# High halves straight from the residual, and squares summed one chunk behind, after the post norms of a two-block model

## The chip, the cores and the metric

The kernel runs on one core of one Trainium2 chip, in one launch. The metric is the device time of an execution in microseconds. The kernel before took 1923.91 us (median of 3 runs, 1922.42 to 1925.71). The profiled execution is a further one.

## The reference, cut to what matters

Two transformer blocks run one after the other on a sequence of 512 tokens with 1024 features, all in float32. Block one mixes by attention and a state space model, then has a feed-forward part. Block two mixes by a convolution and retention, then has a gated feed-forward part and a last gated addition. Every sublayer has the form

```python
y = x * rsqrt(mean(x * x) + EPS) * w          # rmsnorm
h = h + rmsnorm(mixed, norm_mix_post_w)       # "post1"
f = rmsnorm(h, norm_ffn_pre_w)                # "fpre1"
f = square(relu(f @ w_up)) @ w_down
h = h + rmsnorm(f, norm_ffn_post_w)           # "fpost1"; then "pre2", mixing, "post2", "fpre2", ...
x = x + rmsnorm(f, ffn_post_norm)             # "fpost2"
e = sigmoid(x @ w_ple_gate) * (p @ w_ple_proj)
```

So a post norm is added to the residual, and the next pre norm is taken of that sum. At three places (post1 with fpre1, fpost1 with pre2, post2 with fpre2) a matrix product of the pre-normed residual follows at once. At a fourth (fpost2) the product takes the residual itself.

## The kernel before, in words

**Layout.** Features lie on the 128 partitions, in 8 chunks of 128, and the 512 tokens lie along the free axis: `xs` (the residual), `y_u`, `u_hi` and `u_lo` are 128 x 8 x 512. An exact float32 product is made of three fast matmuls (`exact`, L337 to L342): the weight tile and the input are each split into a rounded high half and the rest, and high x high, high x low and low x high are added up in PSUM.

**Weights.** SP loads 512 KB slots into a ring of four (L295 to L302). ScalarE rounds a slot to its high half (`split`, L785), GpSimd makes the low half in two instructions (L314), TensorE waits for that (`lo_done`). ScalarE's split of a slot three ahead (`ahead`) stands in ScalarE's instruction stream, between the other work of that stream.

**The pre norm is pulled through the product.** Behind a post norm the kernel does not wait for the statistics of the new residual. It multiplies the residual by the norm's weight alone, splits that, and starts the product; the factor 1/rms of a token is multiplied into the product's outputs later. `unit_pair` (L357) does the first two output units chunk by chunk: for each of the 8 chunks it waits for `u_ready` and issues six matmuls, three into bank 0 and three into bank 1.

**The statistics.** ScalarE squares a chunk of `xs` into one of two buffers `sq` (`square`, L798), and TensorE adds it over the partitions with a float32 matmul of ones (`stat_chunk`, L370). The buffer is free again when that matmul is done, so the square of chunk c waits for the sum of chunk c-2. After the eighth, VectorE takes the means (`means`, L1312), ScalarE the root (`stat_root`, L804), VectorE a reciprocal with one Newton step and a diagonal matrix (`factors`, L1332 to L1361), and TensorE spreads it over the partitions (`stat_broadcast`, L385). For pre2 and fpre2 this broadcast stands in TensorE's stream directly behind the unit pair (L675, L741); VectorE copies it (`keep_scale`, L1787) and scales the outputs with it. For fpre1 there is no broadcast: VectorE only keeps the means (L1795 to L1797) before it starts on the outputs (L1811).

**Order around the change.** Each engine has one stream, written by hand; an instruction that waits holds up all behind it. VectorE in `post_norm`: `stt` of chunk c (`y_u` times weight times broadcast, L1405), the addition of chunk c-1 to `xs` (L1402), then `behind(c - 1)`, which is the weighting of a chunk into `tmp` (L1766) and, one chunk later, the low half `tmp - u_hi` (L1770). ScalarE: the square of chunk c (L802), then the rounding of `tmp` of chunk c-1 into `u_hi` (L1118). TensorE: ahead of the chunks 0 to 3 of the unit pair two `stat_chunk` each (`early_stats`, L390), and none ahead of the chunks 4 to 7. `y_u` lies in the same memory as `u_hi` and `u_lo`; chunk c of it is last read by the addition of chunk c.

**fpost2.** Its post norm has no `behind`. While VectorE works on it, TensorE makes a small product (`ple_proj`, L761) whose eight outputs ScalarE copies out of PSUM (L1283). After those, ScalarE's stream has the eight roundings of `xs` into `u_hi` (L1286). VectorE's stream has all eight additions and then the eight low halves (L2022). The product that follows is `ple_gate`; its first eviction on ScalarE is a Tanh (L1296).

Of the kernel before, what the change touches and what calls it, by code (L numbers as in the profile page):

```python
# [7 lines left out]
F32 = mybir.dt.float32  # L8
F32R = mybir.dt.float32r
ALU = mybir.AluOpType  # L10
# [120 lines left out]
def block_program(nc, weights, x, p, vectors, constants, att_tables, ret_tables, acs_dram, out):  # L131
# [150 lines left out]
    with block:  # L282
# [51 lines left out]
        def _(pe):  # L334
# [55 lines left out]
            def early_stats(name):  # L390

                q, _ = STATS[name]

                def beside(c):
                    if c < C8 // 2:
                        stat_chunk(q + 2 * c, 2 * c, C8)
                        stat_chunk(q + 2 * c + 1, 2 * c + 1, C8)
                return beside
# [263 lines left out]
            unit_pair(Turn("ffn"), u_hi, u_lo, u_ready, 8, early_stats("fpre1"))  # L662
            ffn_turn(0)
# [10 lines left out]
            unit_pair(turn, u_hi, u_lo, u_ready, 16, early_stats("pre2"))  # L674
            stat_broadcast(STATS["pre2"][1])  # L675
# [64 lines left out]
            unit_pair(Turn("swiglu"), u_hi, u_lo, u_ready, 24, early_stats("fpre2"))  # L740
            stat_broadcast(STATS["fpre2"][1])  # L741
# [34 lines left out]
        def _(act):  # L776
# [335 lines left out]
            def squares_and_scaled(name, first_x, n0):  # L1112

                q, _ = STATS[name]

                def round_scaled(c):
                    act.wait_ge(n_ready, n0 + c + 1)
                    af(u_hi[:, c, :], tmp[:, c % 2, :], ACT.Copy).then_inc(u_hi_ready, 1)  # L1118

                for c in range(C8):  # L1120
                    act.wait_ge(x_ready, first_x + c + 1)
                    square(q + c, c, xs[:, c, :])
                    if c:
                        round_scaled(c - 1)
                round_scaled(C8 - 1)

            squares_and_scaled("fpre1", 0, 8)
# [41 lines left out]
            squares_and_scaled("pre2", 8, 16)  # L1169
# [83 lines left out]
            squares_and_scaled("fpre2", 16, 24)  # L1253
# [52 lines left out]
        def _(dve):  # L1306
# [80 lines left out]
            def post_norm(name, y, eps=EPS, done=x_ready, after=None, input_var=None, behind=lambda c: None,  # L1387
                          skip=()):

                if after:  # L1390
                    for c in range(C8):
                        sum_squares(STATS[name][0], c)
                    dve.wait_ge(out_free[0], OUT0[after][0] + 1)
                    dve.wait_ge(out_free[1], OUT0[after][1] + 1)
                stat(name, eps=eps, input_var=input_var)
                if name == "post1":
                    dve.wait_ge(sem("x_back"), 16)
                first = ("post1", "fpost1", "post2", "fpost2", "ple").index(name) * C8

                def add(c):  # L1400
                    dve.wait_ge(sem("y_scaled"), first + c + 1)
                    tt(xs[:, c, :], xs[:, c, :], y[:, c, :], ALU.add).then_inc(done, 1)  # L1402

                for c in range(C8):
                    stt(out=y[:, c, :], in0=y[:, c, :], scalar=v(name, c), in1=rb[:], op0=ALU.mult, op1=ALU.mult)\  # L1405
                        .then_inc(sem("y_scaled"), 1)
                    if c and (c - 1) not in skip:
                        add(c - 1)
                        behind(c - 1)
                if C8 - 1 not in skip:  # L1410
                    add(C8 - 1)
                    behind(C8 - 1)
# [346 lines left out]
            def scaling(name, first_x, n0):  # L1759


                def scale(c):
                    dve.wait_ge(x_ready, first_x + c + 1)
                    if c >= 2:
                        dve.wait_ge(u_ready, n0 + c - 1)
                    ts(tmp[:, c % 2, :], xs[:, c, :], v(name, c), None, ALU.mult).then_inc(n_ready, 1)  # L1766

                def rest(c):
                    dve.wait_ge(u_hi_ready, n0 + c + 1)
                    tt(u_lo[:, c, :], tmp[:, c % 2, :], u_hi[:, c, :].bitcast(F32), ALU.subtract)\  # L1770
                        .then_inc(u_ready, 1)

                def behind(c):
                    if 1 <= c:
                        scale(c - 1)
                    if 2 <= c:
                        rest(c - 2)
                    if c == C8 - 1:
                        scale(c)
                        rest(c - 1)  # L1780
                        rest(c)
                return behind
# [11 lines left out]
            post_norm("post1", y_u, eps=4 * EPS, after="ffn", behind=scaling("fpre1", 0, 8))  # L1794
# [34 lines left out]
            post_norm("fpost1", ffn_acc, input_var=tiny[:, 56:60], behind=scaling("pre2", 8, 16))  # L1829
# [167 lines left out]
            post_norm("post2", y_u, after="swiglu", behind=scaling("fpre2", 16, 24))  # L1997
# [20 lines left out]
            post_norm("fpost2", y_u, after="ple_proj")  # L2018

            for c in range(C8):  # L2020
                dve.wait_ge(u_hi_ready, 32 + c + 1)
                tt(u_lo[:, c, :], xs[:, c, :], u_hi[:, c, :].bitcast(F32), ALU.subtract).then_inc(u_ready, 1)  # L2022
            for c in range(C8):
# [170 lines left out]
```

## Time and profile before

| | us |
|---|---|
| median of 3 runs (lowest, highest) | 1923.91 (1922.42, 1925.71) |
| the profiled execution's own time | 1922.82 |
| its span, first to last instruction | 1920.9 |
| PE busy (TensorE matmuls) | 1824.6 (95%) |
| PEld busy (TensorE weight loads) | 1434.5 (75%) |
| DVE busy (VectorE) | 870.9 (45%) |
| POOL busy (GpSimd) | 773.4 (40%) |
| ACT busy (ScalarE) | 749.2 (39%) |
| mean granted clock of TensorE | 0.985 |

PE, PEld, DVE, ACT, POOL and SP name the engines; a q behind the name is its sequencer. Times in a trace count from the first instruction. "L1402" is a line of the kernel before. A timeline row gives start, duration, engine, line, operation, output and inputs; xN joins N instructions in a row, and their one duration runs from the first start to the last end. In brackets stands how long the engine had been idle and what released it. Matmul ends are modelled, so their starts are the better measure. A granted clock of 1.00 is 2.4 GHz, 0.50 is 1.2 GHz.

### The profile page before, as it was taken

To read this page: it belongs to the slowest core of one execution; us is meant where nothing else is said; L and a number is where in the kernel's file an instruction comes from. 1 tells how busy PE (TensorE), PEld (TensorE's weight loads), DVE (VectorE), ACT (ScalarE), POOL (GpSimd) and SP (SyncE) were. 2 spreads that over 40 slices of the span, in tenths; PEclk is the share of its full clock that TensorE was granted. 3 is DMA by queue.
4 is the path that set the end of the run, shared out by engine and by line. 5 is a ranking of instruction groups with operands and counts; after the bars stand their busy time and mean duration, and the time that the engine had idled before them with its cause. 6 is when DMAs were issued, how large, how long until landed. Compare 5 with 4: busy or idle time off the path is not lost.

```text
span 1920.9 us, 24210 instructions
## 1 busy us (share of the span) xinstructions
PE 1824.6 (95%) x8390; PEld 1434.5 (75%) x8390; DVE 870.9 (45%) x1677; ACT 749.2 (39%) x1204; POOL 773.4 (40%) x586
## 2 busy tenths in 40 slices
PE   6999999999999999899999999978888999999987
PEld 4777788888888887588888885755465888888865
DVE  5545554777764112521111228999736333320043
ACT  4444555655564222432222333222234333332242
POOL 3323344333334554244444442533131544544532
PEclk9999999999999999999999999989989999999998
DMA  5222243333324232233223331212011333333321
GB/s 175 77 79 60 73 121 110 99 99 98 105 85 139 91 99 88 88 110 92 99 95 98 97 96 48 88 44 66 22 56 44 101 98 98 94 103 104 105 66 44
DMA packets 46639, 170.49 MB, mean 89 GB/s; under 512 B 5184, under 2 KB 5312, under 8 KB 46304
## 3 DMA queue, kind: packets, MB, share of 16 engines
q1 hardware_dynamic: 43776, 156.77, 26.1%
q10 hardware_dynamic: 2784, 12.65, 1.9%
q8 instruction: 52, 0.85, 0.2%
q14 instruction: 27, 0.22, 0.0%
HBM read 167.24 MB, written 2.16 MB: 88 GB/s over the span
## 4 chain that ended last, share of the span: by engine, by line
PE 82%; DVE 12%; issue 3%; DVEq 1%; ACT 1%; DMA 0%; SPq 0%; POOLq 0%; POOL 0%; ACTq 0%
PE bank L340 25%; PE bank L342 24%; PE bank L341 24%; DVE cv_odd L1862 2%; DVE cv L1862 2%; DVE xs L1402 1%; PE bank L451 1%; PE bank L596 1%; DVE diag L1360 1%; PE bank L460 1%; PE bank L473 1%; PE bank L378 1%; DVE y_u L1405 1%; PE bank L388 1%; PE bank L600 1%
## 5 line engine op out<-in xcount | busy, mean ns | idle before, releaser
L314 POOL TENSOR_TENSOR w_lo<-raw,w_hi 128x512 fp32r<-128x512 f32 x578 | 766.6, 1347 | 1116.1 <-ACT w_hi L785 1115.9
L340 PE MATMUL bank<-u_hi,w_hi 128*128 128x512 f32 x1528 | 612.1, 401 | 12.2 <-DVE glu L1838 4.3
L342 PE MATMUL bank<-u_hi,w_lo 128*128 128x512 f32 x1528 | 596.4, 390 | 0.0
L341 PE MATMUL bank<-u_lo,w_hi 128*128 128x512 f32 x1528 | 595.9, 390 | 0.0
L785 ACT ACTIVATE w_hi<-raw 128x1024 fp32r<-128x1024 f32 x289 | 304.1, 1053 | 252.3 <-PE bank L342 249.9
L340 PEld LDWEIGHTS bank<-u_hi,w_hi 128*128 128x128 f32 x1528 | 287.8, 188 | 80.8 <-issue 18.0
L342 PEld LDWEIGHTS bank<-u_hi,w_lo 128*128 128x128 f32 x1528 | 287.5, 188 | 61.7
L341 PEld LDWEIGHTS bank<-u_lo,w_hi 128*128 128x128 f32 x1528 | 288.0, 189 | 60.7 <-issue 3.3
L340 PE MATMUL bank<-v_hi,w_hi 128*128 128x512 f32 x320 | 126.7, 396 | 0.6 <-ACT y_u L824 0.6
L342 PE MATMUL bank<-v_hi,w_lo 128*128 128x512 f32 x320 | 125.7, 393 | 0.0
L341 PE MATMUL bank<-v_lo,w_hi 128*128 128x512 f32 x320 | 124.7, 390 | 0.0
L1330 DVE TENSOR_TENSOR diag<-diag,sq 128x512 f32<-128x512 f32 x36 | 24.8, 690 | 144.3 <-ACT sq L802 143.5
L1819 DVE TENSOR_TENSOR ffn_acc<-ffn_acc,bank 128x512 f32<-128x512 f32 x32 | 22.1, 689 | 142.5 <-PE bank L342 142.5
L1545 DVE SCALAR_TENSOR_TENSOR post<-bank,vec,post 128x511 f32<-128x511 f32 (+2 forms) x96 | 71.8, 748 | 27.8 <-ACT post L898 22.5
L1811 DVE SCALAR_TENSOR_TENSOR tmp<-bank,tmp 128x512 f32<-128x512 f32 x32 | 22.1, 691 | 136.2 <-ACT tmp L1144 136.2
L342 PEld LDWEIGHTS bank<-v_hi,w_lo 128*128 128x128 f32 x320 | 60.1, 188 | 14.1
L341 PEld LDWEIGHTS bank<-v_lo,w_hi 128*128 128x128 f32 x320 | 60.1, 188 | 13.7 <-issue 0.2
L340 PEld LDWEIGHTS bank<-v_hi,w_hi 128*128 128x128 f32 x320 | 60.2, 188 | 13.5 <-issue 1.2
L340 PE MATMUL bank<-h_hi,w_hi 128*128 128x512 f32 x176 | 69.4, 394 | 0.0
L342 PE MATMUL bank<-h_hi,w_lo 128*128 128x512 f32 x176 | 69.0, 392 | 0.0
L341 PE MATMUL bank<-h_lo,w_hi 128*128 128x512 f32 x176 | 68.3, 388 | 0.0
L898 ACT ACTIVATE post<-bank,vec 128x512 f32<-128x512 f32 x32 | 24.9, 778 | 95.5 <-PE bank L342 94.8
(274 smaller groups left out, 2258.5 us busy)
## 6 DMA issues: line engine op xcount, KB each, us to landing
raw<-weights SPq DMA_DIRECT2D x289, 512.0 KB, 3.6
bc<-acs ACTq DMA_DIRECT2D x16, 512.0 KB, 3.8
xs<-x SPq DMA_DIRECT2D x4, 512.0 KB, 5.2
xs<-x ACTq DMA_DIRECT2D x1, 2048.0 KB, 8.0
out<-xs SPq DMA_DIRECT2D x8, 256.0 KB, 2.0
rt<-ret_tables ACTq DMA_DIRECT2D x1, 1536.0 KB, 6.1
dist<-att_tables SPq DMA_DIRECT2D x1, 512.0 KB, 10.5
p_raw<-p ACTq DMA_DIRECT2D x1, 512.0 KB, 7.0
```

The source lines that it names most:

```text
L314: return nc.gpsimd.tensor_tensor(w_lo[:, slot, w], raw[:, slot, w], w_hi[:, slot, w].bitcast(F32), ALU.subtract)
L340: mm(dst, w_hi[:, slot, w], hi, start=first, stop=False)
L341: mm(dst, w_hi[:, slot, w], lo, start=False, stop=False)
L342: return mm(dst, w_lo[:, slot, w], hi, start=False, stop=last)
L378: mm(ps[4][:], ones, cst[:, 0:T], start=True, stop=True)
L785: af(w_hi[:, slot, :], raw[:, slot, :], ACT.Copy).then_inc(hi_done, 1)
L898: af(post[:, 4 * (g % 2) + j, :], ps[job.bank][:], ACT.Identity, scale=vec[:, at + CONV4 - 1:at + CONV4], bias=vec[:, at + CONV4:at + CONV ...
L1330: tt(diag[:], diag[:], sq[:, c % 2, :], ALU.add).then_inc(sq_used, 1)
L1545: last = stt(out=post[:, now, back:T], in0=ps[job.bank][:, 0:T - back], scalar=vec[:, tap:tap + 1], in1=post[:, now, back:T], op0=ALU.mult ...
L1811: stt(out=tmp[:, j % 2, :], in0=ps[j % 2][:], scalar=0.0, in1=tmp[:, j % 2, :], op0=ALU.max, op1=ALU.mult).then_inc(out_free[j % 2], 1)
L1819: tt(ffn_acc[:, j, :], ffn_acc[:, j, :], ps[j % 2][:], ALU.add).then_inc(out_free[j % 2], 1)
L1862: return stt(out=acc, in0=cat31[:, i, t:t + T], scalar=w, in1=acc, op0=ALU.mult, op1=ALU.add)
```

## The change

- **ScalarE** no longer rounds a weighted copy that VectorE made. When chunk c of the residual is ready it writes `u_hi` with one instruction, rounded from `xs` times the weight (Identity with a per-partition scale), and squares the chunk after that.
- **VectorE** no longer weights into `tmp`. The low half is one `scalar_tensor_tensor`: `xs` times weight minus `u_hi`. In `post_norm` with a `behind`, the order for chunk c is: scale `y_u` of chunk c, low half of chunk c-1, addition of chunk c. Without a `behind` the order stays.
- **TensorE** sums the squares of chunk c-1 ahead of chunk c of the unit pair, and those of chunk 7 behind the pair.
- **fpost2** now has a `behind`: the low halves of the plain residual (`plain_rest`) stand between the additions, and not after them.

```diff
 def beside(c):                                  # early_stats, TensorE
-    if c < C8 // 2:
-        stat_chunk(q + 2 * c, 2 * c, C8)
-        stat_chunk(q + 2 * c + 1, 2 * c + 1, C8)
+    if c:
+        stat_chunk(q + c - 1, c - 1, C8)
...
 unit_pair(turn, u_hi, u_lo, u_ready, 16, early_stats("pre2"))     # likewise fpre1, fpre2
+stat_chunk(STATS["pre2"][0] + C8 - 1, C8 - 1, C8)
 stat_broadcast(STATS["pre2"][1])
...
-def squares_and_scaled(name, first_x, n0):      # ScalarE
+def squares_and_scaled(name, first_x):
     q, _ = STATS[name]
-    def round_scaled(c):
-        act.wait_ge(n_ready, n0 + c + 1)
-        af(u_hi[:, c, :], tmp[:, c % 2, :], ACT.Copy).then_inc(u_hi_ready, 1)
     for c in range(C8):
         act.wait_ge(x_ready, first_x + c + 1)
+        af(u_hi[:, c, :], xs[:, c, :], ACT.Identity, scale=v(name, c)).then_inc(u_hi_ready, 1)
         square(q + c, c, xs[:, c, :])
-        if c:
-            round_scaled(c - 1)
-    round_scaled(C8 - 1)
...
 for c in range(C8):                             # post_norm, VectorE
     stt(out=y[:, c, :], in0=y[:, c, :], scalar=v(name, c), in1=rb[:], op0=ALU.mult, op1=ALU.mult)\
         .then_inc(sem("y_scaled"), 1)
-    if c and (c - 1) not in skip:
+    if behind:
+        if c:
+            behind(c - 1)
+        add(c)
+    elif c and (c - 1) not in skip:
         add(c - 1)
-        behind(c - 1)
-if C8 - 1 not in skip:
+if behind:
+    behind(C8 - 1)
+elif C8 - 1 not in skip:
     add(C8 - 1)
-    behind(C8 - 1)
...
-def scaling(name, first_x, n0):                 # VectorE; scale(c) and its schedule are gone
+def scaling(name, n0):
     def rest(c):
         dve.wait_ge(u_hi_ready, n0 + c + 1)
-        tt(u_lo[:, c, :], tmp[:, c % 2, :], u_hi[:, c, :].bitcast(F32), ALU.subtract).then_inc(u_ready, 1)
+        stt(out=u_lo[:, c, :], in0=xs[:, c, :], scalar=v(name, c), in1=u_hi[:, c, :].bitcast(F32),
+            op0=ALU.mult, op1=ALU.subtract).then_inc(u_ready, 1)
+    return rest
...
-post_norm("fpost2", y_u, after="ple_proj")
-for c in range(C8):
+def plain_rest(c):
     dve.wait_ge(u_hi_ready, 32 + c + 1)
     tt(u_lo[:, c, :], xs[:, c, :], u_hi[:, c, :].bitcast(F32), ALU.subtract).then_inc(u_ready, 1)
+post_norm("fpost2", y_u, after="ple_proj", behind=plain_rest)
```

## Rows read from the trace of the kernel before

**Rows 1.** The page: the chain that ended last, share of the span by engine.
```profile
PE 82%; DVE 12%; issue 3%; DVEq 1%; ACT 1%; DMA 0%; SPq 0%; POOLq 0%; POOL 0%; ACTq 0%
```

**Rows 2.** Chain of waits from post1 into the first product: start, us, what.
```profile
787.21 1.41 DVE y_u L1405 x2
...
803.49 1.12 PE bank L373 x2
...
811.43 0.70 DVE tmp L1811
...
812.27 0.47 PE bank L340
```

**Rows 3.** Timeline of VectorE in post1, from one addition to the next round.
```profile
795.97 0.68 DVE L1402 TENSOR_TENSOR xs<-xs,y_u 128x512 f32<-128x512 f32 x1
796.57 0.48 DVE L1766 TENSOR_SCALAR tmp<-xs,vec 128x512 f32<-128x512 f32 x1
...
797.57 0.74 DVE L1405 SCALAR_TENSOR_TENSOR y_u<-y_u,vec,bank 128x512 f32<-128x512 f32 x1
```

**Rows 4.** ScalarE's group with Identity: count, busy us, mean ns, idle before.
```profile
L898 ACT ACTIVATE post<-bank,vec 128x512 f32<-128x512 f32 x32 | 24.9, 778 | 95.5 <-PE bank L342 94.8
```

**Rows 5.** Timeline of TensorE: two sums of squares between two chunks.
```profile
794.68 1.88 PE L373 MATMUL bank<-sq,cst 128*128 128x512 f32 x4
...
796.63 0.40 PE L341 MATMUL bank<-u_lo,w_hi 128*128 128x512 f32 x1
796.86 0.40 PE L342 MATMUL bank<-u_hi,w_lo 128*128 128x512 f32 x1
```

**Rows 6.** Timeline of post1: sum over partitions, means, broadcast.
```profile
781.36 1.13 PE L383 MATMUL bank<-diag,cst 128*128 128x512 f32 x2 [1.41 <-DVE diag L1330]
...
782.70 0.29 DVE L1315 CUSTOM_DVE_ANT_0 diag<-bank,cst 128x128 f32<-128x128 f32 x1
...
783.55 0.08 DVE L1315 DVE_READ_ACCUMULATOR2_ANT tiny<- 128x1 f32 x1
...
786.04 1.13 PE L388 MATMUL bank<-diag,cst 128*128 128x512 f32 x2 [0.98 <-DVE diag L1360]
```

**Rows 7.** Timeline of fpost1 and pre2.
```profile
1160.38 1.40 DVE L1405 SCALAR_TENSOR_TENSOR ffn_acc<-ffn_acc,vec,bank 128x512 f32<-128x512 f32 x2 [1.22 <-PE bank L388]
...
1178.84 0.28 DVE L1315 CUSTOM_DVE_ANT_0 diag<-bank,cst 128x128 f32<-128x128 f32 x1
...
1181.04 2.54 POOL L314 TENSOR_TENSOR w_lo<-raw,w_hi 128x512 fp32r<-128x512 f32 x2 [31.04 <-ACT w_hi L785]
...
1181.26 2.79 DVE L1360 TENSOR_SCALAR diag<-cst,tiny 128x128 f32<-128x128 f32 x4
...
1184.46 1.02 PE L388 MATMUL bank<-diag,cst 128*128 128x512 f32 x2
```

**Rows 8.** Timeline of post2 and fpre2.
```profile
1458.79 1.41 DVE L1405 SCALAR_TENSOR_TENSOR y_u<-y_u,vec,bank 128x512 f32<-128x512 f32 x2 [1.22 <-PE bank L388]
...
1482.89 1.02 PE L388 MATMUL bank<-diag,cst 128*128 128x512 f32 x2
```

**Rows 9.** Busy time behind pre2, 1184 to 1262, by engine: sum, and mean of a 6 us stretch.
```profile
sum 78.00, PE 66.22 PEld 52.19 DVE 74.38 ACT 21.78 POOL 38.23; mean PE 5.09 PEld 4.01 DVE 5.72 ACT 1.68 POOL 2.94
```

**Rows 10.** Stretch behind fpost1's wait: us, busy time (PE, PEld, DVE, ACT, POOL), granted clock, DMA.
```profile
1156.00:1160.00 4.00, 4.00 (x7) 1.50 (x6) 2.06 (x13) 0.20 (x1) 0.00 (x0) 0.68 0.01 2
```

**Rows 11.** Chain of waits behind the last retention head: a broadcast after idle time.
```profile
1400.55 2.08 PE bank L388 x2
```

**Rows 12.** Timeline of fpost2 and the product behind it.
```profile
1854.04 4.26 ACT L1286 ACTIVATE u_hi<-xs 128x512 fp32r<-128x512 f32 x8
...
1859.27 1.28 ACT L1296 ACT_TABLE_LOAD   x1
...
1866.49 0.60 ACT L1296 ACTIVATE ple_tanh<-bank 128x512 f32<-128x512 f32 x1 [5.93 <-PE bank L342]
...
1867.23 0.47 PE L340 MATMUL bank<-u_hi,w_hi 128*128 128x512 f32 x1
```

More of the change, by code:

```diff
@@ L662, in _ @@
             unit_pair(Turn("ffn"), u_hi, u_lo, u_ready, 8, early_stats("fpre1"))
+            stat_chunk(STATS["fpre1"][0] + C8 - 1, C8 - 1, C8)
             ffn_turn(0)
@@ L740, in _ @@
             unit_pair(Turn("swiglu"), u_hi, u_lo, u_ready, 24, early_stats("fpre2"))
+            stat_chunk(STATS["fpre2"][0] + C8 - 1, C8 - 1, C8)
             stat_broadcast(STATS["fpre2"][1])
@@ L1110, in _ @@
             outputs("mix_out", "post1")
[L1112 removed]
+            def squares_and_scaled(name, first_x):
                 q, _ = STATS[name]
[L1116 to L1118 removed]
                 for c in range(C8):
                     act.wait_ge(x_ready, first_x + c + 1)
+                    af(u_hi[:, c, :], xs[:, c, :], ACT.Identity, scale=v(name, c)).then_inc(u_hi_ready, 1)
                     square(q + c, c, xs[:, c, :])
[L1123 to L1127 removed]
+            squares_and_scaled("fpre1", 0)
             act.wait_ge(u_ready, 16)
@@ L1168, in _ @@
             stat_root(k)
-            squares_and_scaled("pre2", 8, 16)
+            squares_and_scaled("pre2", 8)
             stat_root(STATS["pre2"][1])
@@ L1252, in _ @@
             outputs("mix2_out", "post2")
-            squares_and_scaled("fpre2", 16, 24)
+            squares_and_scaled("fpre2", 16)
             stat_root(STATS["fpre2"][1])
@@ L1385, in pre_norm, with post_norm @@
                 rest(C8 - 1)
-            def post_norm(name, y, eps=EPS, done=x_ready, after=None, input_var=None, behind=lambda c: None,
+            def post_norm(name, y, eps=EPS, done=x_ready, after=None, input_var=None, behind=None,
                           skip=()):
@@ L1758, in _ @@
             dve.drain()
-            def scaling(name, first_x, n0):
[L1762 to L1766, printed above, removed]
+            def scaling(name, n0):
                 def rest(c):
                     dve.wait_ge(u_hi_ready, n0 + c + 1)
[L1770 to L1782, printed above, removed]
+                    stt(out=u_lo[:, c, :], in0=xs[:, c, :], scalar=v(name, c), in1=u_hi[:, c, :].bitcast(F32),
+                        op0=ALU.mult, op1=ALU.subtract).then_inc(u_ready, 1)
+                return rest
             def keep_scale(name, dst):
@@ L1793, in _ @@
             nc.vector.memset(ffn_acc[:], 0.0)
-            post_norm("post1", y_u, eps=4 * EPS, after="ffn", behind=scaling("fpre1", 0, 8))
+            post_norm("post1", y_u, eps=4 * EPS, after="ffn", behind=scaling("fpre1", 8))
             dve.wait_ge(sq_used, STATS["fpre1"][0] + C8)
@@ L1828, in _ @@
             dve.drain()
-            post_norm("fpost1", ffn_acc, input_var=tiny[:, 56:60], behind=scaling("pre2", 8, 16))
+            post_norm("fpost1", ffn_acc, input_var=tiny[:, 56:60], behind=scaling("pre2", 16))
             keep_scale("pre2", x_scale)
@@ L1994, in _ @@
             nc.vector.memset(tiny[:, 60:61], 0.0).then_inc(sem("y2_ready"), 4)
-            post_norm("post2", y_u, after="swiglu", behind=scaling("fpre2", 16, 24))
+            post_norm("post2", y_u, after="swiglu", behind=scaling("fpre2", 24))
             keep_scale("fpre2", h_scale)
```

## The prediction

> **What bounds the kernel now.** The page's chain of work comes first: TensorE holds 82% of it and VectorE 12% [rows 1], so a step saves time only where one of these two waits or where a wait of theirs begins. The change touches four places, so the second view is the chain and the timeline around each. I count τ from the first scaling of `y_u` in each: 787.21 in post1 [rows 2], 1160.38 in fpost1 [rows 7], 1458.79 in post2 [rows 8].
>
> In post1 the reader sees VectorE lead. From an addition to the next round's scaling it has three instructions in 1.60 (795.97 to 797.57), and the scaling itself holds the next back by 0.66 (0.74 less the overlap, as the addition's 0.68 holds the next back by 0.60) [rows 3]: a round of 2.26. The last square's sum goes to TensorE at 803.49 (τ 16.28). By then TensorE has only three of its eight chunks behind it; five follow with no sums between them. VectorE takes bank 0 at 811.43, and the third unit starts at 812.27 (τ 25.06) [rows 2]. In pre2 and fpre2 the broadcast goes out the moment the pair ends, at 1184.46 and 1482.89 (τ 24.08 and 24.10) [rows 7, 8]: there the statistics were done while the five last chunks ran, and cost TensorE nothing. That cover is what the change takes away.
>
> **The change part by part.**
>
> *VectorE and ScalarE.* Removed per norm: 8 weightings, worth 0.40 each in VectorE's queue (796.57 to 796.97 of the 1.60 [rows 3]). The low half becomes a `scalar_tensor_tensor`; I take the scaling's 0.74. ScalarE's new instruction is not in the trace. From below it costs what its plain rounding costs, 0.62 (eight in 4.26 at a pace of 0.52 [rows 12]), from above the Identity with a scale and a bias out of PSUM, 0.78 [rows 4]; I take the middle, 0.70. No cover is needed for it: ScalarE has about 1.2 of work in a round above 2. A handoff from engine to engine takes 0.04 to 0.05 (786.04 plus 1.13 to 787.21 [rows 6, 2]). Now the loop: addition 0.68, handoff, `u_hi` 0.70, handoff, low half (holds the next back by 0.66), next addition: 2.13 a round, 2.05 to 2.21 by the bounds. The first low half: scaling 0.74, addition to τ 1.45, `u_hi` to 2.19, low half 2.24 to 2.98. TensorE starts the pair at τ 3.03, where it now starts near 6.
>
> *TensorE.* A sum of squares costs 0.86: two of them and one matmul of 0.23 lie between 794.68 and 796.63 [rows 5]. A chunk is six matmuls at 0.23, 1.37 with the second decimal kept. The new step is thus 2.23, longer than VectorE's round, so TensorE is the bound from its first chunk on. Chunk 7 starts at 3.03 + 7 x 2.23 = 18.64, the pair ends at 20.01, and the sum of chunk 7 is issued there, against 16.28 now. The pair is 3.6 earlier, the last sum 3.7 later.
>
> *fpre1.* VectorE can take means only 1.34 after a sum's issue (781.36 to 782.70), and four take 0.93 (to 783.63) [rows 6]: τ 22.3. The wait for `sq_used` stands ahead of the eviction in VectorE's queue, so bank 0, full since τ 19.5, waits until 22.35, and the third unit starts 0.84 later (811.43 to 812.27 [rows 2]) at 23.2 against 25.06: a gain of 1.9. No DMA is moved: ScalarE's loads of two tables, its split and with it GpSimd's low half and SP's next slot start some 0.6 earlier, on queues that are empty there.
>
> *pre2.* Means at 20.01 + 1.34 = 21.35. From the first mean to the end of the diagonal matrix it takes 5.21 now (1178.84 to 1184.05), because GpSimd starts on a weight slot at 1181.04 and stretches the four diagonal blocks to 2.79; undisturbed, the way from the first mean to the broadcast is 3.34 (782.70 to 786.04) [rows 6, 7]. What starts GpSimd is ScalarE's split, which stands directly behind the root, so the collision moves along. The broadcast goes out at 26.6 against 24.08: a loss of 2.5, and of 0.6 if the collision is missed. TensorE has nothing to do for 5.7 by then. How such a broadcast runs is seen at 1400.55: 2.08 [rows 11], against 1.13, another 0.95. So `x_scale` is 3.5 late. VectorE is busy 74.38 of the 78 us that follow [rows 9], so this reaches the end; a slow start of the next units does not.
>
> *fpre2.* Same chain without the collision: 21.35 + 3.34 = 24.7 against 24.10, a loss of 0.6. TensorE idles 3.8. After the wait for fpost1's own statistics the granted clock was 0.68 over 4 us [rows 10], so it ran at 1.2 GHz for 0.64 of that stretch and lost 1.3. Here the half level can fall on the broadcast (0.95), on the first matmuls of a stage that TensorE bounds (1.3), on both, or into the short wait between. Bounds 0 to 2.3, taken 1.2: a loss of 1.8. Alone: the Trainium skill, "TensorE: Matmul & The Clock Gate", section "Why this matters for your kernels", says to keep idle gaps between bursts short because the array falls back to half its clock; by that rule, which rows 10 and 11 bear out, both broadcasts count as slow, and fpre2 comes to 1.6 at least.
>
> In fpre1 TensorE's new wait is 2.3 (20.9 to 23.2), and what follows is matmuls alone. Bounds 0 and the 1.3 of rows 10; no row decides, so I take the middle, 0.7.
>
> *fpost2.* The first low half now stands in VectorE's stream ahead of the second addition. It waits for ScalarE's first `u_hi`, and ScalarE reaches that only behind its eight copies of `ple_proj`, at 1854.04 [rows 12]. Seven additions that were finished under the small product are queued behind this wait. From then on a round is low half 0.60, addition 0.68, handoff, `u_hi` 0.62, handoff: 1.99, against TensorE's 1.37. `u_hi` of chunk 0 ends at 1854.66, the low half of chunk 7 starts at 1854.71 + 7 x 1.99 = 1868.6, and `u_hi` of chunk 7 ends just ahead of it. ScalarE then has a split and a table load before its Tanh: the load starts 0.97 behind the last `u_hi` now (1858.30 to 1859.27) and takes 1.28, so the Tanh starts at 1870.85 against 1866.49 and the third unit at 1871.6 against 1867.23: a loss of 4.4, or 3.7 if only TensorE's end counts. GpSimd's next low half moves behind 1869.6, and its 2.54 [rows 7] end before the fourth unit needs them near 1877.
>
> *Sum.* -1.9 + 0.7 + 3.5 + 1.8 + 4.4 = +8.5 on the profiled execution, whose own time is 1922.82 (span 1920.9 and 1.9 around it): 1931.3. The median of the runs lies 1.1 above that execution, so I predict 1932.
>
> **The rivals.** *Slower, but without the extra prices.* The clock stays at 1.00 and GpSimd misses the diagonal blocks: -1.9 + 0.6 + 0.6 + 3.7 to 4.4 = +3.0 to +3.7, 1927 to 1928. For it: each price hangs on a few tenths of timing. Against it: idle stretches of this kind ended at the half clock in rows 10 and 11, and the collision follows the root.
>
> *Faster: VectorE's instructions were the bound, and fewer of them pass straight through.* 24 weightings of 0.40 are 9.6 us: 1914. The mechanism would need the last sum not to be waited for: the broadcast stays covered only if that sum is issued by τ 24.1 - 4.68 = 19.4 (4.68 is 781.36 to 786.04 [rows 6]); a step of 2.15 instead of 2.23 on TensorE would do it. For it: VectorE makes up the chain inside the norms. Against it: TensorE's own step carries the sums, and fpost2 has no weighting to save. The Trainium skill, "VectorE: DVE Perf Modes", section "Rules for kernel authors", says of chained VectorE instructions that their number should be cut; by that rule this rival is the result, and the rows hold against it that the number falls on an engine that stops being the bound.
>
> *fpost2 costs nothing.* The wait would have to fall inside TensorE's backlog; the rest gives +4.2, 1928. Against it: TensorE has no work left after the small product.
>
> *Much slower.* The collision with GpSimd and the half clock spread: twice the prices, +13 or more, 1937.
>
> **How the numbers follow.** My forecast has 0.64, its own range 1929 to 1936 (its sum with 0 and full prices of the clock). The cheap version has 0.14, fpost2 for nothing 0.07, faster 0.08, much slower 0.07. Low 1926 takes in the cheap versions, high 1936 the full prices; the two ends left out hold 0.15 to 0.2. About 0.2%, 3.9 us, is what a measurement of this kernel can tell from no change: 1927.8. Faster by that: 0.08. Within: the cheap version, and half of the one without fpost2, 0.17. Slower: 0.75.
>
> **What would show it.** After: VectorE's round near 2.1 in the norms and TensorE without gaps from chunk 0 to the last sum; the broadcasts of pre2 and fpre2 held up by the diagonal blocks of VectorE and not by matmuls, the first for more than 5; a granted clock below 1 behind both; in fpost2 a stretch of some 9 us in which VectorE does nothing, then TensorE working 1.4 of every 2. The prediction is wrong if TensorE's pair still ends last behind the broadcast's operands, or if the additions of fpost2 run under the small product.

## The result

| | us |
|---|---|
| changed kernel, median of 7 (lowest, highest) | 1936.04 (1934.27, 1945.85) |
| kernel before on the same chip, median of 7 | 1925.55 (1921.91, 1927.58) |
| ratio, 95% interval | 1.0064 (1.0045 to 1.0083) |
| run again beside other kernels, median of 5 | 1935.92 (1935.49, 1936.58) |
| kernel before beside it, median of 21 | 1924.84 (1922.19, 1926.87) |
| ratio of that, 95% interval | 1.0054 (1.0040 to 1.0068) |
| changed kernel, profiled execution: time, span, granted clock | 1936.45, 1934.7, 0.981 |

The change makes the kernel 10 to 11 us slower. The direction was forecast; the size, +8.5 and 1932.0, was too small, and the measured median lies just above the top of the range. Some of the distance is no matter of the change: the forecast stood on 1923.91 for the kernel before, and that kernel took 1925.55 here. The sum itself was 2.6 us short. The highest of the seven times, 1945.85, is an execution at a mean granted clock of 0.934, where the other six have 0.980 to 0.983.

The chain of waits has the same shape as before [rows 1]: TensorE 81%, VectorE 12%. So the places decide. Cut at the first scaling in each post norm (before: [rows 7, 8]), the profiled executions compare so. "End" is the last instruction.

| us | start to post1 | post1 to fpost1 | fpost1 to post2 | post2 to fpost2 | fpost2 to end |
|---|---|---|---|---|---|
| before | 787.21 | 373.17 | 298.41 | 383.84 | 78.27 |
| changed | 789.88 | 371.18 | 302.72 | 388.59 | 82.33 |
| changed, run again | 788.95 | 371.18 | 302.73 | 388.57 | 82.27 |
| difference, changed to before | (+2.67) | -1.99 | +4.31 | +4.75 | +4.06 |

The first column holds no changed instruction; over twelve profiles it lies anywhere from 787.2 to 790.4, so its 2.67 is scatter of one execution. The other four sum to +11.1, which is also the difference of the two medians beside each other (1935.92 - 1924.84). That the two agree so well is in part chance: the profiled execution of the kernel before, 1922.82, is 2.0 below the median of that kernel beside the second timing, so a sum of stretches and a difference of medians can be up to some 2 us apart here. The forecast had -1.2, +3.5, +1.8 and +4.4 for them.

### The profile page after: what moved, and what is told of

Read it like the earlier page. It is cut to its first block, busy times and chain, and to the rows that moved or that the text cites. A ratio compares the mean times of both kernels' runs of the same rounds, so it can differ in the third digit from the quotient of the medians.

```text
span 1934.7 us, 24144 instructions
## 1 busy us (share of the span) xinstructions
PE 1828.3 (95%) x8390; PEld 1438.1 (74%) x8390; DVE 865.6 (45%) x1653; ACT 752.1 (39%) x1204; POOL 773.8 (40%) x586
## 4 chain that ended last, share of the span: by engine, by line
PE 81%; DVE 12%; issue 3%; ACT 2%; DVEq 1%; DMA 0%; SPq 0%; POOLq 0%; POOL 0%; ACTq 0%
PE bank L340 24%; PE bank L342 24%; PE bank L341 24%; DVE cv_odd L1843 2%; DVE cv L1843 2%; DVE diag L1354 1%; DVE xs L1396 1%; DVE u_lo L1761 1%; ACT u_hi L1118 1%; PE bank L450 1%; PE bank L595 1%; PE bank L459 1%; PE bank L472 1%; PE bank L388 1%; PE bank L378 1%
## 5 line engine op out<-in xcount | busy, mean ns | idle before, releaser
L340 PE MATMUL bank<-u_hi,w_hi 128*128 128x512 f32 x1528 | 620.1, 406 | 13.5 <-DVE u_lo L2001 4.3
L1800 DVE TENSOR_TENSOR ffn_acc<-ffn_acc,bank 128x512 f32<-128x512 f32 x32 | 22.1, 690 | 142.5 <-PE bank L342 142.5
```

The source lines that it names most:

```text
L340: mm(dst, w_hi[:, slot, w], hi, start=first, stop=False)
L1800: tt(ffn_acc[:, j, :], ffn_acc[:, j, :], ps[j % 2][:], ALU.add).then_inc(out_free[j % 2], 1)
```

## The profile after

VectorE in post1 (timeline: start, us, engine, line, operation, output and inputs; answers to [rows 3]):

```profile
793.41 0.74 DVE L1399 SCALAR_TENSOR_TENSOR y_u<-y_u,vec,bank 128x512 f32<-128x512 f32 x1
794.28 0.75 DVE L1761 SCALAR_TENSOR_TENSOR u_lo<-xs,vec,u_hi 128x512 fp32r<-128x512 f32 x1
794.95 0.68 DVE L1396 TENSOR_TENSOR xs<-xs,y_u 128x512 f32<-128x512 f32 x1
795.55 0.74 DVE L1399 SCALAR_TENSOR_TENSOR y_u<-y_u,vec,bank 128x512 f32<-128x512 f32 x1
```

Scaling to scaling is 2.14 us (forecast 2.13, before 2.26). VectorE did get faster inside the norm.

From pre2's last sum to its broadcast and the copy of it, three timelines (TensorE; then GpSimd and VectorE together), and VectorE's diagonal line by itself (count, shortest, median and longest ns). They answer to [rows 7]:

```profile
1181.36 1.02 PE L373 MATMUL bank<-sq,cst 128*128 128x512 f32 x2
1189.69 2.08 PE L388 MATMUL bank<-diag,cst 128*128 128x512 f32 x2 [7.32 <-DVE diag L1354]
```

```profile
1184.62 4.94 POOL L314 TENSOR_TENSOR w_lo<-raw,w_hi 128x512 fp32r<-128x512 f32 x4 [33.57 <-ACT w_hi L787]
...
1184.84 4.80 DVE L1354 TENSOR_SCALAR diag<-cst,tiny 128x128 f32<-128x128 f32 x4
1191.81 0.69 DVE L1768 COPY x_scale<-bank 128x512 f32<-128x512 f32 x1 [2.17 <-PE bank L388]
```

```profile
L1354 DVE TENSOR_SCALAR diag<-cst,tiny x4: 1139/1298/1299, 1184.8 to 1188.3; 128x128 f32<-128x128 f32 x4
```

TensorE has no matmul for 7.32 us, and VectorE's diagonal blocks hold it up, no longer the unit pair. They take 4.80 and not the 2.79 of before: GpSimd now has four instructions (two weight slots) beside them and not two. The broadcast then runs at half clock. Counted from fpost1's first scaling (1161.06), the last sum is at 20.3, the broadcast at 28.6, `x_scale` at 30.8.

fpre2 (answers to [rows 8]), and the granted clock around it (us, busy times, clock, DMA):

```profile
1488.54 2.07 PE L388 MATMUL bank<-diag,cst 128*128 128x512 f32 x2 [3.39 <-DVE diag L1354]
1492.45 0.76 PE L340 MATMUL bank<-u_hi,w_hi 128*128 128x512 f32 x1 [1.83 <-DVE sq L1986]
1493.01 0.63 PE L341 MATMUL bank<-u_lo,w_hi 128*128 128x512 f32 x1
1493.43 0.63 PE L342 MATMUL bank<-u_hi,w_lo 128*128 128x512 f32 x1
...
1498.50 0.40 PE L342 MATMUL bank<-u_hi,w_lo 128*128 128x512 f32 x1
```

```profile
1480.00:1488.00 8.00, 5.16 (x18) 3.01 (x16) 3.18 (x18) 2.96 (x5) 0.00 (x0) 1.00 0.00 0
1488.00:1498.00 10.00, 7.63 (x15) 4.92 (x16) 5.22 (x9) 3.99 (x5) 5.86 (x5) 0.51 0.16 54
1498.00:1500.00 2.00, 2.00 (x9) 1.59 (x9) 0.00 (x0) 0.00 (x0) 2.00 (x2) 0.89 0.85 254
```

The half level begins with the broadcast and lasts some 10 us, through the copy's wait and 13 matmuls of the third unit, which start 0.43 apart where the full clock has them 0.23 apart.

fpost2 (answers to [rows 12]): VectorE's first low half with its wait, ScalarE's end of the stretch, TensorE's third unit.

```profile
1864.42 0.69 DVE L2001 TENSOR_TENSOR u_lo<-xs,u_hi 128x512 fp32r<-128x512 f32 x1 [9.91 <-ACT u_hi L1280]
1865.03 0.68 DVE L1396 TENSOR_TENSOR xs<-xs,y_u 128x512 f32<-128x512 f32 x1
```

```profile
1877.70 0.63 ACT L1280 ACTIVATE u_hi<-xs 128x512 fp32r<-128x512 f32 x1 [1.36 <-DVE xs L1396]
1878.24 1.04 ACT L787 ACTIVATE w_hi<-raw 128x1024 fp32r<-128x1024 f32 x1
1879.30 1.28 ACT L1290 ACT_TABLE_LOAD   x1
1880.60 0.60 ACT L1290 ACTIVATE ple_tanh<-bank 128x512 f32<-128x512 f32 x1
```

```profile
1881.34 0.47 PE L340 MATMUL bank<-u_hi,w_hi 128*128 128x512 f32 x1 [0.56 <-ACT ple_tanh L1290]
```

VectorE stands for 9.91, as forecast, with seven additions queued behind the wait; the kernel before made them under the small product. Then it goes at a pace of 1.99. From the first scaling (1852.37) the Tanh is at 28.2 and the third unit at 29.0, against 23.9 and 24.6.

## The experiments

All are variants of the changed kernel except e7, and each was timed in five rounds beside the kernel before, with median and ratio below. Differences to the changed kernel are to its second timing, 1935.92. All stretches come from one profile each, so they hold one execution's clock, and their sums and the medians need not agree:

| us | post1 to fpost1 | fpost1 to post2 | post2 to fpost2 | fpost2 to end | median | ratio to before |
|---|---|---|---|---|---|---|
| e1 fpost2 as before | 371.16 | 304.28 | 388.19 | 79.83 | 1932.90 | 1.0036 (1.0023 to 1.0050) |
| e2 clock kept | 372.74 | 302.29 | 384.77 | 81.62 | 1931.95 | 1.0032 (1.0020 to 1.0044) |
| e3 splits behind diagonal | 372.73 | 299.84 | 388.15 | 82.25 | 1933.20 | 1.0039 (1.0026 to 1.0053) |
| e5 last sums ahead | 370.47 | 301.94 | 382.41 | 82.60 | 1926.55 | 1.0006 (0.9996 to 1.0016) |
| e6 three repairs | 370.88 | 297.47 | 382.40 | 80.88 | 1920.92 | 0.9986 (0.9977 to 0.9996) |
| e7 before, fpost2 alone changed | 373.73 | 297.21 | 383.80 | 81.67 | 1928.59 | 1.0016 (1.0007 to 1.0025) |
| e9 sums two ahead | 374.30 | 300.13 | 385.54 | 82.38 | 1935.03 | 1.0045 (1.0031 to 1.0058) |
| e10 second split later | 371.19 | 302.73 | 388.64 | 82.28 | 1936.28 | 1.0058 (1.0045 to 1.0071) |
| e11 repairs and clock | 370.47 | 298.63 | 382.41 | 77.96 | 1918.76 | 0.9972 (0.9961 to 0.9982) |

**e8, the changed kernel again.** No edit.

> The changed kernel itself beside the others, to have its time and its trace from the same chip. Theory: 10.5 to 12.5 us slower than the kernel before; post1's first scaling again near 787.3 as in all other kernels (the 789.9 of its first profile is a stretch at half clock near 226 us, in code that is the same), from fpost1 to post2 303 to 304, from post2 to fpost2 388.5 with fpre2's third unit at 28.7 and at half clock, the end 82.3. Rival (the 2.7 us at the front belong to the change): 789.9 again.

1935.92, 11.1 slower. The three stretches and the end repeat to 0.06. The front came out between the two theories, at 788.95; with the first profile's 789.88, e9's 789.85 and e10's 790.36 on one side and 787.2 to 788.1 in the eight other profiles, it is scatter. A stretch at half clock near 225 us stands in these four and in e2 (788.0), and in none of the other seven.

**e2, the clock alone.**

```diff
 stat_chunk(STATS["pre2"][0] + C8 - 1, C8 - 1, C8)
+keep_clock(7)                    # matmuls into a bank that nobody reads
 stat_broadcast(STATS["pre2"][1])
...
+keep_clock(3)
 stat_broadcast(STATS["fpre2"][1])
+keep_clock(2)
```

> The changed kernel with matmuls whose result nobody reads put into TensorE's waits: 7 ahead of pre2's broadcast, 3 ahead of fpre2's and 2 behind it. Nothing else moves: the statistics stay as late as they are. Theory (the half clock behind the longer waits is a price of its own, 1.0 on each broadcast and 2.7 on fpre2's third unit, whose matmuls go at a pace of 0.43 instead of 0.23): 4 to 5 us faster than the changed kernel, both broadcasts taking about 1.05 instead of 2.08, fpre2's third unit starting 1 us earlier and running at a pace of 0.23. Rival (my forecast's size: the half level costs 0.95 in pre2 and 1.2 in fpre2): 2 us faster. Rival (the matmuls in the wait hold the broadcasts back or do not keep the clock): no gain.

TensorE's timeline around fpre2's broadcast:

```profile
1484.20 2.74 PE L378 MATMUL bank<-cst 128*128 128x512 f32 x6
1487.75 1.13 PE L388 MATMUL bank<-diag,cst 128*128 128x512 f32 x2 [0.81 <-DVE diag L1357]
1488.71 1.88 PE L378 MATMUL bank<-cst 128*128 128x512 f32 x4
1490.71 0.47 PE L340 MATMUL bank<-u_hi,w_hi 128*128 128x512 f32 x1
1491.01 0.39 PE L341 MATMUL bank<-u_lo,w_hi 128*128 128x512 f32 x1
```

The broadcast is as late as before the edit (24.74 behind the first scaling, 24.76 there), but takes 1.13, and the unit behind it goes at 0.23. The stretch from post2 to fpost2 loses 3.8 of its 4.75. In pre2 `x_scale` comes 0.9 earlier, with 0.4 at the end of the stretch, less than the scatter. Between medians 4.0 us: the theory's lower end, and near twice the size that the forecast gave to the clock at these two broadcasts (0.95 and 1.2).

**e5, the place of the last sums.** The sums of chunks 5, 6 and 7 go ahead of chunk 6, in all three pairs.

```diff
 def beside(c):
-    if c:
+    if 1 <= c <= 5:
         stat_chunk(q + c - 1, c - 1, C8)
+    if c == 6:
+        for k in (5, 6, 7):
+            stat_chunk(q + k, k, C8)
...
-stat_chunk(STATS["pre2"][0] + C8 - 1, C8 - 1, C8)    # likewise fpre1, fpre2
```

> The changed kernel with one change of order in TensorE: the sums of the last three chunks (5, 6 and 7) go ahead of the pair's chunk 6 instead of one behind each chunk, in fpre1, pre2 and fpre2. The last square is ready at 17.8 us behind the first scaling, so the last sum should be issued there instead of at 20.3, and chunks 6 and 7 run beside the statistics. Theory (the last sum's place in TensorE's queue is what made the statistics late, and the long wait behind it is what halved the clock): broadcast of fpre2 at 22.3 instead of 24.8 with under 1.5 us of idle time before it and at full clock, unit 2 at 25.3 instead of 28.7 with a pace of 0.23: 6 us there; pre2's broadcast 2.5 to 3.5 earlier; fpre1's third unit 1 us earlier; together 8 to 11 us faster than the changed kernel, near the kernel before. Rival (the clock falls all the same, because of the work of the stretch and not of its last wait): 5 to 6 us faster. Rival (the pair's end, which comes 1.1 later, is what the next unit waits for): no gain.

TensorE's timeline in fpre2 (first scaling 1460.19):

```profile
1476.06 3.08 PE L373 MATMUL bank<-sq,cst 128*128 128x512 f32 x6
...
1482.53 1.13 PE L388 MATMUL bank<-diag,cst 128*128 128x512 f32 x2 [0.63 <-DVE diag L1354]
1485.49 0.47 PE L340 MATMUL bank<-u_hi,w_hi 128*128 128x512 f32 x1 [1.83 <-POOL w_lo L314]
```

The two last chunks now run beside the statistics. The wait ahead of the broadcast is 0.63 instead of 3.39, the broadcast goes out at 22.3 and runs at full clock, the next unit at 25.3: 6.2 off this stretch, as the theory had it. fpre1's stretch loses 0.7. In pre2 the broadcast comes 2.4 earlier (26.3) with the diagonal blocks still at 4.81 and itself still at 2.07; of that, 0.8 shows in the profile's stretch. Between medians 9.4, of which these three stretches hold 7.7 and the front 1.2 (787.78 against 788.95). By either count the lateness of the last sum and the half clock behind the wait that it makes are the larger half of the loss.

**e3 and e10, the collision in pre2.** e3 holds both of ScalarE's next splits until the diagonal matrix is done. e10 leaves the first where it is and holds only the eviction of glu's first bank and the second split.

```diff
 stat_root(STATS["pre2"][1])
+act.wait_ge(diag_ready, STATS["pre2"][1] + 1)        # e3
 turn = Turn("glu")
 for n in range(4):
     ahead(turn, 2 * n)                               # a split
+    if n == 0:
+        act.wait_ge(diag_ready, STATS["pre2"][1] + 1)   # e10
     ready(turn, 0, n)
```

> The changed kernel with one wait added in ScalarE: behind the root of pre2 it waits for VectorE's diagonal matrix before it rounds the next two weight slots, so that GpSimd starts its low halves only then. Theory (GpSimd's two slots stretch the four diagonal blocks from 0.88 to 4.80, and that is on the path): the diagonal blocks take 0.9, the broadcast of pre2 goes out 3.9 earlier and x_scale is ready 3.9 earlier; 3 to 4 us faster than the changed kernel, since VectorE bounds the convolution behind it. Rival (GpSimd's work is only moved, and stretches VectorE's next instructions, the copy of x_scale and the first products, by as much): x_scale 2 us earlier at most and less than 1.5 us faster at the end.

> The changed kernel, with ScalarE's first eviction and second weight split of glu held until VectorE's diagonal matrix of pre2 is done; its first split stays directly behind the root. Theory (the diagonal blocks take 4.80 and not the 2.79 of before because the pair now ends before the root, so nothing holds ScalarE between its two splits and GpSimd gets two slots in a row): the diagonal blocks take 2.8, the broadcast of pre2 goes out at 26.6 behind the first scaling instead of 28.7, x_scale is ready at 28.8 instead of 30.8, and the stretch from fpost1 to post2 takes 301 to 301.5 instead of 302.7: 1 to 2 us faster than the changed kernel. Rival (GpSimd's one slot stretches the blocks as long, because they start and end with it): 4.8 again and no gain.

e3's timelines, VectorE and GpSimd:

```profile
1183.88 0.88 DVE L1355 TENSOR_SCALAR diag<-cst,tiny 128x128 f32<-128x128 f32 x4
1185.98 0.69 DVE L1769 COPY x_scale<-bank 128x512 f32<-128x512 f32 x1 [1.22 <-PE bank L388]
...
1190.31 1.62 DVE L1828 TENSOR_TENSOR cat<-glu,x_scale 128x512 f32<-128x512 f32 x1
```

```profile
1185.93 8.58 POOL L314 TENSOR_TENSOR w_lo<-raw,w_hi 128x512 fp32r<-128x512 f32 x6 [35.89 <-ACT w_hi L787]
```

e10's, VectorE, GpSimd and ScalarE's:

```profile
1185.33 2.74 DVE L1356 TENSOR_SCALAR diag<-cst,tiny 128x128 f32<-128x128 f32 x4
1190.24 0.69 DVE L1770 COPY x_scale<-bank 128x512 f32<-128x512 f32 x1 [2.17 <-PE bank L388]
1191.00 1.26 DVE L1814 COPY tiny<-tiny 128x4 f32<-128x4 f32 x1
```

```profile
1185.10 2.50 POOL L314 TENSOR_TENSOR w_lo<-raw,w_hi 128x512 fp32r<-128x512 f32 x2 [33.57 <-ACT w_hi L787]
1189.72 2.52 POOL L314 TENSOR_TENSOR w_lo<-raw,w_hi 128x512 fp32r<-128x512 f32 x2 [2.13 <-ACT w_hi L787]
```

In e3 the blocks take 0.88, `x_scale` is there at 25.9 instead of 30.8 (3.9 by the blocks, the rest by a broadcast that now runs at full clock), and the stretch is 2.9 shorter; between medians 2.7, under the theory's 3 to 4. Part of the rival is true: GpSimd's six instructions now run beside the glu products, one of which takes 1.62 instead of 0.69.

In e10 the local part came out as expected: 2.74, a broadcast at 26.6, `x_scale` at 28.7. So the 4.80 came from the second slot. It is freed by the pair's end, as ScalarE's timeline shows, in the kernel before and then in the changed kernel:

```profile
1179.92 1.04 ACT L785 ACTIVATE w_hi<-raw 128x1024 fp32r<-128x1024 f32 x1
1183.98 0.60 ACT L1177 ACTIVATE glu<-bank 128x512 f32<-128x512 f32 x1 [3.02 <-PE bank L342]
```

```profile
1183.50 1.04 ACT L787 ACTIVATE w_hi<-raw 128x1024 fp32r<-128x1024 f32 x1
1184.44 0.58 ACT L1171 ACTIVATE glu<-bank 128x512 f32<-128x512 f32 x1
1184.92 1.05 ACT L787 ACTIVATE w_hi<-raw 128x1024 fp32r<-128x1024 f32 x1
```

In the kernel before, the pair's end came behind the root, and ScalarE's eviction and second split had to wait 3.02 for it; in the changed kernel the pair is over first, and the two splits follow each other at once. The expected gain of 1 to 2 us did not come. The second slot now falls on the small copy behind `x_scale`, 1.26 instead of 0.17; the first glu product starts 1.0 earlier (32.9 behind the first scaling, 33.9 in the changed kernel), and the stretch is no shorter.

How much of a late `x_scale` arrives at post2? The start of that first product, behind the first scaling, against the stretch: before 28.7 and 298.4; e7, with the same code there, 28.7 and 297.2; e3 30.2 and 299.8; e9 30.3 and 300.1; e5 31.5 and 301.9; e2 33.0 and 302.3; changed 33.9 and 302.7; e1, with the same code there, 33.9 and 304.3. From the kernel before to the changed one that is 4.3 for 5.1, so most of the delay arrives, with a scatter of 1.2 to 1.6 between profiles of the same code. In that e10's 1.0 may be lost; no run shows it.

**e1 and e7, fpost2 from both sides.** e1 puts the old order back into the changed kernel; e7 puts the new one alone into the kernel before.

```diff
-post_norm("fpost2", y_u, after="ple_proj", behind=plain_rest)    # e1; e7 is the reverse, in the kernel before
+post_norm("fpost2", y_u, after="ple_proj")
+for c in range(C8):
+    dve.wait_ge(u_hi_ready, 32 + c + 1)
+    tt(u_lo[:, c, :], xs[:, c, :], u_hi[:, c, :].bitcast(F32), ALU.subtract).then_inc(u_ready, 1)
```

> The changed kernel, with fpost2's order alone put back: VectorE runs all additions first and then the eight low halves. Theory (the wait in VectorE's stream for the first u_hi costs 4.4 at the Tanh, and 4.06 of the span came behind the first scaling of fpost2): 4.0 to 4.4 us faster than the changed kernel, with the third unit of ple_gate again 24.6 us behind the first scaling of fpost2 (28.97 in the changed kernel). Rival (the span behind fpost2 is bound by ScalarE's copies and evictions, and the wait merely sits beside them): 0 to 1 us faster.

> The kernel before with fpost2's part of the change alone: the low half of chunk c-1 ahead of the addition of chunk c in VectorE's stream. Theory: 4.1 to 4.4 us slower than the kernel before, all of it behind the first scaling of fpost2, with the third unit of ple_gate at 29.0 instead of 24.6. Rival (the half of the difference that taking this part out of the changed kernel gave back, 2.5 in the profile, is all that it costs): 2 to 3 us slower.

ScalarE's first Tanh, in e7 (first scaling 1842.33) and then in e1 (1850.87), and TensorE at the head of e1's pair:

```profile
1870.53 0.60 ACT L1296 ACTIVATE ple_tanh<-bank 128x512 f32<-128x512 f32 x1
```

```profile
1876.34 0.60 ACT L1290 ACTIVATE ple_tanh<-bank 128x512 f32<-128x512 f32 x1 [7.58 <-PE bank L342]
```

```profile
1864.19 0.47 PE L340 MATMUL bank<-u_hi,w_hi 128*128 128x512 f32 x1 [2.46 <-DVE u_lo L2002]
...
1865.23 0.63 PE L341 MATMUL bank<-u_lo,w_hi 128*128 128x512 f32 x1
1865.65 0.63 PE L342 MATMUL bank<-u_hi,w_lo 128*128 128x512 f32 x1
```

e7 has the Tanh at 28.2, the whole 4.3 late; at the end of the span it is 3.4, between medians 3.75, between the theory and the rival. The other 0.9 goes with the clock of a later place: 60 to 64 us behind the first scaling the profile of the kernel before has 3.4 us at half clock, and e7's has none. e1 gave 3.0 back between medians, under the theory, and its Tanh is at 25.5, not 23.9. The clock is why: in the old order TensorE waits 2.46 between the small product and the pair, and in this execution it came out of that wait at full clock and fell to half a few matmuls later, for about eight of them. The kernel before had the same 2.46 without the fall. So the fall cost 1.6 under the old order in e1 and nothing in the profile of the kernel before. The new order waits 2.02 there, and the clock fell behind it in e3, e5 and e9 (0.79 over the stretch from 12 to 20 behind the first scaling, 1.00 in the changed kernel), but their Tanh stands at 28.2 all the same: paced by VectorE, the new order loses nothing to the clock. What the new order costs is 4.4 against an execution without the fall and near 2.8 against the other, 3 to 4 in the median.

**e9, the old order of the sums under the new VectorE round.**

```diff
 def beside(c):
-    if c:
-        stat_chunk(q + c - 1, c - 1, C8)
+    if c < C8 // 2:
+        stat_chunk(q + 2 * c, 2 * c, C8)
+        stat_chunk(q + 2 * c + 1, 2 * c + 1, C8)
```

> The changed kernel with the kernel before's order of sums in TensorE: two sums ahead of each of the first four chunks, none behind. ScalarE and VectorE stay as changed. Theory (the order of the sums alone decides what the shorter VectorE round is worth): chunk 3 now waits for the last square at 17.8, the pair ends near 25.6 instead of 21, so fpre1's third unit starts at 26.4 (23.4 changed, 25.1 before), 3 us lost; fpre2's broadcast goes out at 25.6 right behind the pair and at full clock, 3 us faster than changed; pre2's at 26.2, still stretched by GpSimd, and at full clock, 2.5 faster. Together 2 to 3 us faster than the changed kernel. Rival (the statistics are late because of VectorE's own order, not of TensorE's): the last sum stays behind 20, and no gain.

Its timeline: pre2's broadcast, and the diagonal blocks (first scaling 1164.15).

```profile
1189.77 1.02 PE L388 MATMUL bank<-diag,cst 128*128 128x512 f32 x2
```

```profile
1185.55 2.81 DVE L1352 TENSOR_SCALAR diag<-cst,tiny 128x128 f32<-128x128 f32 x4
```

The places came as expected: last sum at 17.8, fpre1's third unit at 26.6, both broadcasts right behind the pair (25.6) at full clock, the diagonal blocks back at 2.8 as the pair ends behind the root again. The stretches change by +3.1, -2.6 and -3.0, a sum of -2.5. The medians differ by 0.9 only, under the theory's 2 to 3, and the intervals overlap, so as a time it settles nothing. As a picture it does: with the shorter VectorE round in place, where the sums stand decides which of the stretches wins.

**e6 and e11, a version that beats both.** e6 is e5, e3 and e1 in one. e11 adds to that

```diff
+keep_clock(2)
 outputs_and_norm("ple_gate", "ple", u_hi, u_lo, u_ready, 32)
```

> The changed kernel with three repairs together: the last three sums ahead of chunk 6, ScalarE's two weight splits of pre2 behind the diagonal matrix, fpost2's order as before. Theory: the stretch from fpost1 to post2 loses its late x_scale (broadcast 22.3 behind the first scaling, diagonal blocks 0.9, x_scale near 23.5 where the kernel before has 25.1) and takes 297 to 299 us, against 298.4 before and 302.7 in the changed kernel; from post2 to fpost2 382.4 (383.8 before, 388.6 changed); from post1 to fpost1 370.4 (373.2 before); the end as before. Together 4 to 6 us faster than the kernel before, some 15 to 17 faster than the changed kernel. Rival (the late x_scale was not what held the convolution up, so early statistics give nothing there): level with the kernel before, or 2 us faster.

> The kernel with the three repairs, and two matmuls whose result nobody reads in TensorE's wait of 2.46 us between ple_proj and ple_gate. Theory (in some executions this wait lets the clock fall, and eight or nine matmuls of fpost2's pair then go at half speed, 1.6 us; in the kernel before, too): the first Tanh of ple_gate at 23.9 behind the first scaling instead of 25.5, the stretch behind that scaling 78.3 to 79.3 instead of 80.9; 1 to 2 us faster than the three repairs alone, 5 to 7 us faster than the kernel before. Rival (the matmuls delay the pair, or the clock falls all the same): level with the three repairs.

e6 in pre2 (VectorE, then TensorE; first scaling 1158.25), and e11's first Tanh (1839.64):

```profile
1179.67 0.87 DVE L1355 TENSOR_SCALAR diag<-cst,tiny 128x128 f32<-128x128 f32 x4
1181.76 0.69 DVE L1769 COPY x_scale<-bank 128x512 f32<-128x512 f32 x1 [1.22 <-PE bank L388]
```

```profile
1180.60 1.12 PE L388 MATMUL bank<-diag,cst 128*128 128x512 f32 x2 [0.63 <-DVE diag L1355]
```

```profile
1863.47 0.60 ACT L1292 ACTIVATE ple_tanh<-bank 128x512 f32<-128x512 f32 x1 [5.91 <-PE bank L342]
```

e6 is 3.9 faster than the kernel before, a hair under the 4 to 6 expected, and 15.0 faster than the changed kernel. Broadcast 22.35, `x_scale` 23.5, stretches as expected; only the end has 80.9 and not 78.3. Of these 2.6, 1.6 stand at the Tanh (25.5), because the clock fell behind fpost2's wait again; the other 1.0 comes later and goes with 6.8 us at half clock, 61 to 68 behind the first scaling, where the kernel before has 3.4. e11 has the Tanh at 23.8, an end of 77.96 and 1918.76 us, 6.2 faster than the kernel before. Its profile alone doesn't show that the two matmuls kept the clock, as the kernel before had no fall without them; that its median is 2.2 under e6's, near the 1 to 2 expected, speaks for it, though the two intervals overlap.

So the changed kernel lost its time to the places of the last sums, the low halves of fpost2 and the second split, and with these put right it beats the kernel before. What part of the gain the shorter VectorE round has is not shown: no run puts e5's order of sums on the old round. There TensorE starts at 5.98 and has eight chunks of 1.37 and six sums of 0.86 left, so without waits its pair would end near 22.1 (an estimate from these rows; 24.1 as it stands, 21.5 in e5), and the old round has its last sum at 16.3, ahead of e5's 17.8. Much of the gain may be the order's.

## Why the prediction came out as it did

- **Right: VectorE's round, TensorE's step, and which of them is the bound.** Forecast 2.13 and 2.23, with the last sum at 20.0 and the means at 21.35; measured 2.14, 2.25, 20.3 and 21.4. TensorE has no gap from the first chunks to the last sum. That the means fit to 0.05 is luck: the last sum came 0.3 later than forecast, and the first mean 1.06 behind it, not 1.34.
- **fpre1: -1.9 right, the +0.7 for the clock not met in four of six profiles that keep the sums one behind.** Third unit at 23.4 (23.2 forecast), a gain of 1.6; stretch -2.0. e2 and e3 show the price that was feared: 372.7 instead of 371.2, a price of 1.5 where the upper bound was 1.3. That bound was read from a window that begins inside the half level [rows 10]. The window of the same length 1 us earlier has a clock of 0.57, 3.4 us at half, a price of 1.7 (columns as in [rows 10]):

```profile
1155.00:1159.00 4.00, 4.00 (x7) 1.45 (x5) 2.78 (x21) 0.20 (x1) 0.00 (x0) 0.57 0.01 2
```

- **pre2: the mechanism right, the collision too small.** "The collision moves along" at 2.79 was the step that failed here. The collision grew to 4.80, since the early end of the pair released a second slot to GpSimd; the broadcast went out at 28.6 and not at 26.6. `x_scale` was 5.6 late instead of 3.5, the first glu product 5.1, and 4.3 of it arrived at post2. The forecast let all of its 3.5 arrive, so two errors cancel in part, and the term as a whole is only 0.8 short. e10 shows the forecast's own 26.6 as soon as the second slot is held back. The Trainium skill, "SBUF — State Buffer", section "Who interferes with whom", says that some VectorE instructions and a GpSimd instruction exclude each other for the whole instruction; the rows agree: each of the four blocks took up to 1.30 beside four GpSimd instructions of 1.24 (4.94 by 4), 0.22 (0.88 by 4) with none, and 2.74 for all four beside two.
- **fpre2: the step that failed, and the term that was mis-sized most.** The place was right, the broadcast at 24.76 (forecast 24.7). The step that failed is the price of the half clock, "Bounds 0 to 2.3, taken 1.2": it was 1.05 on the broadcast (2.07 against 1.02 in [rows 8]) plus 13 matmuls 0.2 longer each, 2.6, together 3.7, and e2 gives 3.8 back. The stretch is 4.75 longer where 1.8 was forecast, more than the whole 2.6 by which the sum was short. The upper bound came from one stretch [rows 10] in which the half level was short. The same trace of before had a longer one, at the start of retention, where four matmuls follow an idle time of 7.47, then a wait of 1.05, then a dense unit (its window, columns as above):

```profile
1260.38:1270.38 10.00, 8.95 (x24) 5.66 (x23) 9.21 (x14) 1.08 (x2) 3.73 (x3) 0.63 0.34 105
```

  At a mean of 0.63 over 10 us with TensorE busy for 8.95, the half level holds 7.4 of this window, (1 - 0.63) x 10 / 0.5. With the wait of 1.05 taken out that is a price of some 3.2, an estimate from this row. That stood to be read. The forecast named both places where the half level can fall, and gave the two together little more than the price of one.
- **fpost2: right**, 4.4 forecast, 4.4 at the third unit, 4.06 at the end of the span. That the clock can cost the old order 1.6 (e1, e6) was not seen.
- **The rivals.** "Faster, for fewer instructions" needed the last sum by 19.4 and a TensorE step of 2.15. It got neither in the changed kernel (20.3 and 2.25). In e5 the last sum comes at 17.8, and 9.4 is regained, but that is 1926.55, level with the kernel before, and not the rival's 1914. "Much slower" was near the truth in kind, half clock and GpSimd, though its "twice the prices" put the time at 1937 and over.
- **The range.** Its top, 1936, is said to be the sum with the full prices of the clock. Those give -1.9 + 1.3 + 3.5 + 2.9 + 4.4 = +10.2, a median of 1934.1, so the top already lay 2 us above the working, and the measured 1936.04 still passed it.

Open: how often the clock falls in the waits of fpre1 and fpost2, for which a handful of profiles is too few, how much of the 1.0 us that e10 wins at the first glu product is kept, which is less than that stretch scatters, and what e5's order of sums would give under the old VectorE round.

## What to carry to other kernels

Work that is placed behind the last chunk of a product loses the cover of that product; before moving a statistic there, ask what TensorE has left to run while it travels through three engines. A wait that TensorE gains should be priced with the half clock on everything behind it until it recovers, and the longest such stretch in the trace is a safer bound than the nearest one, read from a window that holds all of it. And when a stage ends earlier, look at what it was holding back: here one bank's eviction had kept GpSimd's second slot away from the critical VectorE instruction.

## What the hardware showed that was not expected

- One lone broadcast in the middle of two waits (3.39 and 1.83) did not bring the clock back: it stayed at half for 10 us.
- A wait of 2.46 us ahead of fpost2's pair ended in a fall to half clock in e1 and e6 and not in the kernel before, with the same instructions on TensorE. Behind the new order's wait of 2.02 the clock fell in e3, e5 and e9 and not in the changed kernel (both profiles), e2, e7 and e10. In e11, with two matmuls in the wait, it stayed full, in one profile.
- GpSimd's low halves held up VectorE's diagonal blocks one for one: 0.88 beside none, 2.74 beside two, 4.80 beside four instructions of some 1.25.
- The same code up to post1 took 787.2 to 790.4 in twelve profiles.
